# Wider moving operand for the V products of a two-layer decoder trunk

## The diff under test

Four V slabs now form a group. The two half-slots of a step hold the same four chunks of the 2048 rows for two different slab pairs, and lie side by side in SBUF, so one matmul moves 512 columns. `Z[0]` takes the first 128 tokens and `Z[1]` the second 128, 512 columns each, over four steps; then both are evicted, by two activations. A step begins once both of its halves are ready, and gives both back at its end.

```diff
+            def load_half(w, t, half, src, k0):
+                slot = half_slot(w, half)
+                sp.wait_ge(lo_done, 2 * now(w, t) + half + 1)
+                sp.dma_start(raw[:, slot], w_slabs[bass.ds(src, 1), :, k0:k0 + 8, :]
+                             .rearrange("a p k n -> p (a k) n")).then_inc(raw_in[slot], 16)
...
+            def load_values(w, v0):
+
+                group, quad = (w - v0) // 4, (w - v0) % 4
+                for half in range(2):
+                    load_half(w, None, half, v0 + 2 * (2 * group + half) + quad // 2, 8 * (quad % 2))
...
             def evict_v(w, v0, layer):
-                pair = (w - v0) // 2
-                if (w - v0) % 2:
+                group = (w - v0) // 4
+                if (w - v0) % 4 == 3:
                     product(w, None)
-                    act.activation(V[:, :, 2 * P * pair:2 * P * (pair + 1)],
-                                   Z[(v0 + pair) % 2][:].rearrange("p (a b) -> p a b", a=QT), ACT.Copy)\
-                       .then_inc(z_free[(v0 + pair) % 2], 2)
+                    for q in range(QT):
+                        act.activation(V[:, q, 4 * P * group:4 * P * (group + 1)], Z[q][:], ACT.Copy)\
+                           .then_inc(z_free[q], 2)
...
+            def v_uses(v0, b, group):
+                return (v0 + 1 - b) // 2 + 1 + 2 * group
+
             def slab_v(w, v0):
 
-                pair, second = (w - v0) // 2, (w - v0) % 2
-                b = (v0 + pair) % 2
-                bank = Z[b]
-                if not second:
-                    pe.wait_ge(z_free[b], (v0 + 1 - b) // 2 + 1 + 2 * (pair // 2))
+                group, quad = (w - v0) // 4, (w - v0) % 4
+                s = half_slot(w, 0)
                 for half in range(2):
-                    s = half_slot(w, half)
                     pe.wait_ge(lo_done, 2 * w + half + 1 + 4)
-                    for k in range(4):
-                        c = 8 * second + 4 * half + k
-                        upper, lower = flat(whi[:, s, 2 * k:2 * k + 2, :]), flat(wlo[:, s, 2 * k:2 * k + 2, :])
-                        for q in range(QT):
-                            out, tokens = bank[:, q * SEQ:(q + 1) * SEQ], slice(q * P, (q + 1) * P)
-
-                            mm(out, hhi[:, c, tokens], upper, start=(c == 0 and q == 0), stop=False,
-                               skip_group_check=True)
-                            mm(out, hlo[:, c, tokens], upper, start=False, stop=False, skip_group_check=True)
-                            last = mm(out, hhi[:, c, tokens], lower, start=False, stop=(c == KC - 1),
-                                      skip_group_check=True)
-                    last.then_inc(pe_half, 1)
+                for k in range(4):
+                    c = 4 * quad + k
+                    upper, lower = (part[:, s:s + 2, 2 * k:2 * k + 2, :].rearrange("p s b n -> p s (b n)")
+                                    for part in (whi, wlo))
+                    for q in range(QT):
+                        if c == 0:
+                            pe.wait_ge(z_free[q], v_uses(v0, q, group))
+                        out, tokens = Z[q][:].rearrange("p (s n) -> p s n", s=2), slice(q * P, (q + 1) * P)
+                        mm(out, hhi[:, c, tokens], upper, start=(c == 0), stop=False)
+                        mm(out, hlo[:, c, tokens], upper, start=False, stop=False)
+                        last = mm(out, hhi[:, c, tokens], lower, start=False, stop=(c == KC - 1))
+                last.then_inc(pe_half, 2)
```

More of the change, by code:

```diff
@@ L257, in load_units @@
                       .then_inc(ada_in[slot], 16)
+            def load_half(w, t, half, src, k0):
[3 more added lines that the diff above has]
+                             .rearrange("a p k n -> p (a k) n")).then_inc(raw_in[slot], 16)
             def load_slab(w, t):
                 for half in range(2):
[L261 to L264, removed]
+                    load_half(w, t, half, now(w, t), 8 * half)
+            def load_values(w, v0):
+                group, quad = (w - v0) // 4, (w - v0) % 4
+                for half in range(2):
+                    load_half(w, None, half, v0 + 2 * (2 * group + half) + quad // 2, 8 * (quad % 2))
             for p in range(4):
@@ L274, in step @@
             def step(w, t):
-                load_slab(w + AHEAD, t)
+                if V0 <= w + AHEAD < G0:
+                    load_values(w + AHEAD, V0)
+                elif V1 <= w + AHEAD < G1:
+                    load_values(w + AHEAD, V1)
+                else:
+                    load_slab(w + AHEAD, t)
                 load_units(*units_at(w), t)
-            for w0, w1 in ((10, 34), (34, 48), (48, 62), (62, 72), (72, 110), (110, 125), (125, 131),
-                           (131, 132), (132, N_SLABS - AHEAD)):
-                if w0 in (34, 62, 110, 131):
+            for w0, w1 in ((10, 22), (22, 30), (30, 34), (34, 48), (48, 62), (62, 72), (72, 99), (99, 107),
+                           (107, 110), (110, 125), (125, 131), (131, 132), (132, N_SLABS - AHEAD)):
+                if w0 in (22, 34, 62, 99, 110, 131):
                     for w in range(w0, w1):
@@ L850, in attend @@
                     pe.wait_ge(pt_copied, a + 1)
-                    b = (v0 + h // 2) % 2
-                    pe.wait_ge(z_free[b], (v0 + 1 - b) // 2 + 1 + 2 * (h // 4 + 1))
+                    for b in range(2):
+                        pe.wait_ge(z_free[b], v_uses(v0, b, h // 4 + 1))
                     pe.wait_ge(mod_done, 6 if layer == 0 else 10)
```

## The program it belongs to

```python
h = _rms(x, norm_g[l]) * (1.0 + scl) + shift
z = h @ ev_w_in[e]
u_a, q, k, v, g = jnp.split(z, _offsets(EVEN_WIDTHS), axis=-1)
...
y = jnp.concatenate([_pool_mixer(u_a, pool_w[e], pool_scale[e]),
                     _moba_attention(q, k, v)], axis=-1)
...
x = x + gate_res * ((y * jax.nn.silu(g)) @ w_out[l])
```

## Where the time went without the edit

| what | value |
|---|---|
| median of 3 runs | 1023.13 us (1022.77 to 1023.72) |
| span of the profiled execution | 1022.7 us |
| PE busy / DVE busy / ACT busy | 961.2 (94%) / 835.0 (82%) / 437.6 us (43%) |
| L810, L812, L813, V products, 128x256, x256 each | 283 to 288 ns mean of one |
| L401 ACT `whi<-raw`, mean | 1060 ns |
| L1029 DVE `wlo<-raw,whi`, mean | 1223 ns |
| L1040 DVE `acc<-ada,cact,acc`, mean | 1285 ns |
| L438 ACT `V<-bank`, 128x512, x8, median | 578 ns |
| first V product / last one of layer 2, start | 249.7 / 808.8 us |
| PE waits for DVE `PD` (L845 <- L1224), whole span | 1.1 us in 3 |
| granted TensorE clock in both V stages | 1.00 |

### One profiled run, no edit

How to read it: one execution, slowest core, us unless ns; L and a number is a source line. 1 busy time by engine, 2 the same in 40 slices (tenths; PEclk the granted TensorE clock), 3 DMA queues, 4 the chain that set the end, 5 groups by cost and what they waited for, 6 DMA issues and landing times.

```text
span 1022.7 us, 20334 instructions
## 1 busy us (share of the span) xinstructions
PE 961.2 (94%) x7776; PEld 952.6 (93%) x7776; DVE 835.0 (82%) x1244; ACT 437.6 (43%) x693; POOL 46.7 (5%) x63
## 2 busy tenths in 40 slices
PE   5197799999999999999999999999999999999997
PEld 5197699999999999999999999999999999999997
DVE  4898987987889778887877898888999886878842
ACT  3132125434555444433344444444445554743331
POOL 1000000001010000000000000000010100000000
PEclk9997798999999999999999999999999999999999
DMA  9999888889776788899857755644445455588961
GB/s 334 324 331 344 320 301 317 321 287 370 285 280 230 278 273 288 315 350 361 318 194 267 239 195 178 192 137 160 159 154 183 157 174 194 191 308 305 335 227 45
DMA packets 71095, 261.34 MB, mean 256 GB/s; under 512 B 7904, under 2 KB 8032, under 8 KB 70768
## 3 DMA queue, kind: packets, MB, share of 16 engines
q1 hardware_dynamic: 68544, 250.86, 69.4%
q0 software_dynamic: 2480, 9.50, 2.6%
HBM read 256.07 MB, written 4.19 MB: 254 GB/s over the span
## 4 chain that ended last, share of the span: by engine, by line
PE 79%; DVE 10%; DMA 6%; issue 2%; ACT 1%; SPq 0%; DVEq 0%; POOL 0%; ACTq 0%; POOLq 0%
PE bank L708 20%; PE bank L709 19%; PE bank L710 19%; DMA ada<-ada_units 6%; DVE acc L1040 5%; PE bank L810 3%; PE bank L813 3%; PE bank L812 3%; DVE wlo L1029 3%; PE bank L845 1%; PE bank L725 1%; PE bank L778 1%; PE bank L727 1%; PE bank L728 1%; PE bank L762 1%
## 5 line engine op out<-in xcount | busy, mean ns | idle before, releaser
L401 ACT ACTIVATE whi<-raw 128x1024 fp32r<-128x1024 f32 x282 | 297.2, 1060 | 453.1 <-PE bank L710 335.0
L1029 DVE TENSOR_TENSOR wlo<-raw,whi 128x1024 fp32r<-128x1024 f32 x282 | 341.6, 1223 | 93.5 <-ACT whi L401 93.0
L708 PE MATMUL bank<-hhi,whi 128*128 128x256 f32 x1168 | 337.1, 289 | 2.7 <-DVE wlo L1029 1.0
L709 PE MATMUL bank<-hlo,whi 128*128 128x256 f32 x1168 | 330.4, 283 | 0.0
L710 PE MATMUL bank<-hhi,wlo 128*128 128x256 f32 x1168 | 330.3, 283 | 0.0
L1040 DVE SCALAR_TENSOR_TENSOR acc<-ada,cact,acc 128x1024 f32<-128x1024 f32 x176 | 226.1, 1285 | 36.4 <-DMA ada<-ada_units 20.5
L708 PEld LDWEIGHTS bank<-hhi,whi 128*128 128x128 f32 x1168 | 223.9, 192 | 6.1 <-issue 3.8
L709 PEld LDWEIGHTS bank<-hlo,whi 128*128 128x128 f32 x1168 | 224.1, 192 | 0.1
L710 PEld LDWEIGHTS bank<-hhi,wlo 128*128 128x128 f32 x1168 | 223.9, 192 | 0.0
L708 PE MATMUL bank<-ghi,whi 128*128 128x256 f32 x512 | 147.9, 289 | 0.0
L709 PE MATMUL bank<-glo,whi 128*128 128x256 f32 x512 | 144.9, 283 | 0.0
(11 more groups left out here) (166 smaller groups left out, 1082.1 us busy)
## 6 DMA issues: line engine op xcount, KB each, us to landing
raw<-w_slabs SPq DMA_DIRECT2D x282, 512.0 KB, 4.7
ada<-ada_units SPq DMA_DIRECT2D x192, 512.0 KB, 6.3
X<-xT SPq DMA_DIRECT2D x1, 2048.0 KB, 7.5
x_dram<-X POOLq DMA_DIRECT2D x4, 512.0 KB, 5.4
outT<-X POOLq DMA_DIRECT2D x4, 512.0 KB, 5.6
V<-pool_w POOLq DMA_DIRECT2D x1, 1024.0 KB, 5.4
U<-xT POOLq DMA_DIRECT2D x2, 512.0 KB, 9.0
V<-xT POOLq DMA_DIRECT2D x2, 512.0 KB, 4.8
```

What stands on the lines that cost most here:

```text
L401: act.activation(whi[:, slot], raw[:, slot], ACT.Copy).then_inc(hi_done, 1)
L708: mm(out, whi[:, s, k, :], ahi[:, c, :], start=(c == 0), stop=False)
L709: mm(out, whi[:, s, k, :], alo[:, c, :], start=False, stop=False)
L1029: dve.tensor_tensor(wlo[:, s], raw[:, s], whi[:, s].bitcast(F32), ALU.subtract)\
```

## Timing with the edit

The kernel now needs 2.1% more time.

The kernel after the change took 1044.89 us (1042.46 to 1046.01, 4 runs), the kernel before 1023.38 us on the same chip: 21.5 us more, ratio 1.0211, 95% interval 1.0193 to 1.0228.

A forecast was written before the change was run, and what follows sets the result against it. The prediction took TensorE to bound the kernel in both V stages. Its terms, -9.6 + 18.4 + 2.6 and up to 2 more, made about +12 us: 1035 us, range 1028 to 1042.

The forecast's parts named there:

- the direction: Whole kernel: the change makes it slower, about +12 us, with a chance of 0.87 for slower and 0.08 for faster.
- the main cause: Last four V steps of each layer: late release makes `PD` late, TensorE stands still 2.3 us, 8 times, 18.4 us.
- the term for the matmuls: V steps: 24 matmuls of 0.215 us replace 48 of 0.12 us, 0.6 us less in 16 steps, 9.6 us.
- the waits at the head of V steps: Starts of V steps: added waits for banks and `lo`, 2.6 us and up to 2 more.
- the eviction of both banks at the fifth V step: Fifth V step: its banks are evicted late, costing about 0.5 us in layer 1 and 2.1 in layer 2.
- the second `lo`: Each V stage's beginning: VectorE's second `lo`, needed at the start of a step, may cost another 1 us.
- a case of 1044 us: V stages: a 512-column matmul of 0.24 us would win nothing and give 1044 us; no separate chance was given.

## Review

### Why the prediction was right and wrong

**Right: the direction and the main cause.** The change was forecast to lose because it gives both half-slots back only at the end of a V step, so that VectorE's `PD`, which stands behind `lo` in VectorE's order, comes late at the last four V steps of each layer. This is the main cause of the measured 21.5 us (1023.4 to 1044.9 us). Late release put alone into the kernel before cost 20.8 us; making `PD` before `lo` in the changed kernel brought its overhead down to 3.5 us. The forecast said 3.5 us from the last V matmul to a ready `PD` and 2.3 us of standstill; measured were 3.44 us to the transposes, against 1.22 us before. The head work between two V steps grew by the same 2.2 us (from 1.69 to 3.91 us, and where a head's output is made too from 2.34 to 4.56): 17.8 us at eight places, where 18.4 were forecast.

**Wrong, first: the term for the matmuls.** 9.6 us were to be saved, from 0.215 us per 512 columns, read off a two-pass float32 product. The wide matmul took 0.23 us, and a V step 5.54 us in place of 5.84: 0.30 us in each of 16 steps, 4.8 us. With the 512 columns laid in one piece it still took 0.23 us, so the layout was not at fault; the float32 row, in truth two passes over 256 columns, did not carry over to one fp32r matmul of 512. The 256-column row itself would have told more: 0.12 us for 256 columns is 13 ns above 256 / 2.4 GHz, and the wide one, at 0.227 to 0.231 us, is 14 to 18 ns above 512 / 2.4 GHz. The Trainium skill, "TensorE: Matmul & The Clock Gate", section "Back-to-back issue gap", gives N / 2.4 + 2.5 ns for an isolated matmul at the full clock, which would be 109 and 216 ns here, and about 131 ns per matmul for a sustained stream at N = 512; the traces show 120 ns and 227 to 231 ns, and the measurement decides.

**Wrong, second: the clock, left out of the sum.** Behind three of the eight waits for `PD` TensorE was granted 1.2 GHz for a few microseconds. Between 285 and 289 us the granted clock was 0.59 and a wide matmul cost 0.43 us. Step 29 took 1.65 us more than a step at the full clock, step 30 with the head work before it 1.6, and the head work behind step 108 with the next slab 1.6: about 4.9 us. The forecast had no such term and gave no reason for leaving it out. In the kernel whose waits for `PD` were filled with 1.95 us of small products, the first stage kept a clock of 1.00 and lost 3.3 us less, which shows the link for that stage in that execution. That kernel's whole time was no better, since the clock fell elsewhere, behind a 1.51 us wait for a bank. The same page, section "What's actually happening", says that the throttled clock is the default and activity releases it; the trace agrees in kind, with 0.59 behind one standstill of 1.96 us, and 1.00 behind another of the same length. So these runs do not tell which of the waits brings a fall. That one can come was in the trace before: its granted clock was 0.60 between 80 and 90 us, where TensorE was busy for 3.4 us of 10, though it was 1.00 in both V stages. A term for that risk belonged in the range.

**Wrong, third, and small: the waits at the head of V steps.** Forecast were 0.5 and 2.1 us for the eviction of both banks at the fifth V step, and up to 2 us for the second `lo`. Measured were 0 and 1.6 us, and 0.8 and 0.3 us. Not foreseen was the first V step of a layer: it needs the bank of the last K slab at once, which ScalarE frees behind two roundings (0.55 and 1.5 us). These idle times are 4.8 us together, where 2.6 to 4.6 were forecast. They are counted from a matmul's modelled end, 0.16 us behind the start of the next one; from start to start, against a V step without a wait, the heads of steps cost 5.9 us.

By measured terms: -4.8 (matmuls), +17.8 (`PD`), +4.9 (clock), +5.9 (heads of steps) is 23.8 us; the two stages show 24.1 us. The two profiled executions differ by 19.9 us in all, since the one after was 3.4 us ahead at the first V matmul and gained 0.8 us between the stages; the medians differ by 21.5. The forecast of +12 us missed by 9.5 us, about what the first two errors hold, 4.8 and 4.9 us. The forecast also named a case of 1044 us, in which a 512-column matmul takes 0.24 us and wins nothing. That the measured 1044.9 us falls there is luck: the matmul took 0.23 us and won 4.8 us, and the clock took as much away.

With `PD` repaired the change was still not a gain, +3.5 us (ratio 1.0039, 1.0021 to 1.0056): the 4.8 us won on the matmuls went into the waits for banks and halves, 1.6, 1.5, 0.7 and 0.3 us in the second layer's stage and 0.8 and 0.6 us in the first.

### What to carry to other kernels

Before a step is made to take its buffers together and give them back together, ask what stands behind the refill in the order of each in-order engine: here one diagonal matrix, 0.67 us of work behind one subtraction, held TensorE up for 2.2 us a step, and moving it ahead won back 18 us. Price a wider matmul from the start-to-start distance of the same kind of matmul, not from one of another type. Where a busy TensorE is to get new standstills of 1.5 to 2 us, as here, add a term for the clock (each fall cost 1.5 to 1.65 us), and expect it to fall at some of them and not at others.

### What the runs showed of the hardware

- 512 fp32r columns, with a new stationary operand each time, cost 0.23 us from start to start at the full clock and 0.43 us at 1.2 GHz; 256 columns cost 0.12 and 0.21 us. One piece of 512 columns or two of 256 made no difference.
- The granted clock fell to half behind a TensorE standstill of 1.96 us in three profiles at the same place (0.59 in the changed kernel, 0.57 with late release alone, 0.57 with operands in one piece), and in the kernel with filled waits behind one of 1.51 us (0.53), though waits of the same length elsewhere left it at 1.00. Behind the last wait of 1.96 us in layer 2 it fell in one of three profiles (0.52 in the changed kernel).
